# Windowed attention with a sink: heads one at a time against heads in pairs on the two row halves of TensorE

## The chip, the cores and the metric

The program runs on one core of a Trainium2 chip. The metric is the device time of one execution, in microseconds. Three executions of the kernel before took 3881.29 us in the median (3875.98 to 3884.08).

## The reference, cut to what matters

The program is a stack of several layers on 512 rows of 1024 columns. The change touches one mixer near its end: attention of 16 query heads over 4 key and value heads of width 64 (four query heads share one key head), with a window of 128 positions to either side, 256 context rows that every query sees, and one learned "sink" logit for each head that takes part in the softmax and is then dropped.

```python
def gqa_sink_attend(q, k, v, mask, sinks):
    qg = q.reshape(B, Q, GQA_KV_HEADS, GQA_GROUP, HEAD_DIM_2)
    s = jnp.einsum('bqkgd,bnkd->bkgqn', qg, k) * (HEAD_DIM_2 ** -0.5)
    s = jnp.where(mask, s, NEG_INF)
    p = jax.nn.softmax(jnp.concatenate([s, sink], axis=-1), axis=-1)[..., :-1]
    return jnp.einsum('bkgqn,bnkd->bqkgd', p, v)
```

Each block of 128 queries sees its own block of keys, its neighbours (masked to the window) and the context. Before it stand the products with the input weights and a rotation of queries and keys; behind it stand an output product and a feed-forward layer, which the change leaves alone.

## The kernel before, in words

The program is a row of stages. In a stage every engine runs its own list in order, and semaphores tie the lists together; `run` puts a barrier between stages. The stage in question is `mix_c` (from line 1789).

**Products.** The weights come as four slabs of 384 columns, one for each key head: four query heads (256 columns), the key (64) and the value (64). For each slab TensorE makes six products, one for each row tile: four tiles of x at 384 columns and two tiles of context at 128. A product is eight contraction steps of three matmuls each (`mm3`, lines 374 to 378: the high parts, and two cross terms with the low parts). ScalarE copies a product out of PSUM (lines 1897 to 1899), VectorE rotates queries and keys (`turn_angles`, lines 1502 to 1511), TensorE transposes the tile into `tr` (line 1846) and ScalarE copies it to `qT` (line 1905). The key is copied twice, so that it stands under both row halves: head 0 of a pair lies in rows 0 to 63, head 1 in rows 64 to 127.

**Attention.** A unit is one head on one tile of 128 queries, 16 units for a slab, 64 in all. It has four pieces:

- S: the scores, in blocks of 128 keys: four blocks for the first and the last tile, five for the two in the middle (line 1862, 64 rows of the array). Behind each neighbour block a bf16 matmul with an identity adds the window's mask (line 1864, 128 rows). The fp32 matmuls of S and W stand in the trace as two records each.
- X: VectorE finds the maximum (line 1954) and folds the sink in (1955, 1956); ScalarE takes the exponential with its row sum (1921) and that of the sink (1922).
- T: TensorE transposes the probabilities, four blocks into `tr` (1871), a fifth into the score bank (1875); VectorE copies the four (1951), ScalarE the fifth (1915).
- W: the product with the values, 64 columns a block, into `outp` (1883), scaled and copied out by ScalarE (1926).

An earlier mixer (`mix_ab`, line 1601) scores two heads for each of its units in its first half, one in rows 0 to 63 and one in rows 64 to 127, each in its own score bank with a matmul of 512 columns and one of 256; the program lists both matmuls of the one head before those of the other.

**The order.** `attended(16)` lists the pieces as S(t), T(t-1), X(t), W(t-2), and `spread` deals them over ten of the twelve steps of a slab; a step (`hp`) starts with half a product of the *next* slab. So a group of 16 units runs beside the six products of the next slab, the pipeline is filled and emptied in each group, and the last group (the fourth) has no products beside it. Scores, probabilities and transposed probabilities are held twice (`t % 2`).

```python
for j in range(-1, 4):
    for hp in range(12):
        ...
        for piece, v in plan.get(hp, ()) if j >= 0 else ():
```

**Slabs.** Weights are split into a high and a low part: ScalarE makes the high part of a piece of 1536 columns (line 334), VectorE the low part (341). The two pieces of the next slab are split behind the first two products of a group (`act_pump`, `dve_pump`). They are in-order work of these two engines like all the rest.

Of the kernel before, what the change touches and what calls it, by code (L numbers as in the profile page):

```python
# [11 lines left out]
ALU = mybir.AluOpType  # L12
# [116 lines left out]
def build(nc, A, out):  # L129
# [1658 lines left out]

    def mix_c(y):
# [3 lines left out]
        sinks = loc("sinks", [P, 16])  # L1793
        ring = loc("ring", [P, 3, 384])
# [6 lines left out]
        SC = HD2 ** -0.5  # L1801
        of = lambda c: slice(c * P, (c + 1) * P)
        WIDE = lambda t: 2 * (t // NT) + (0, 0, 1, 2)[t % NT]
        plan = spread(attended(16), 2, 12)
# [5 lines left out]
        def turned_tile(j, hp):  # L1810

            if hp == 1 and j >= 0:
                return NTC * j + NTC - 1
            return NTC * (j + 1) + (hp - 3) // 2 if hp % 2 and hp >= 3 and j + 1 < 4 else None
# [5 lines left out]
        def pe(e):  # L1820
            tr_busy = None
            for j in range(-1, 4):
                for hp in range(12):
                    if j + 1 < 4:
                        i, half, p = hp // 2, hp % 2, NTC * (j + 1) + hp // 2
                        if hp == 0:
                            wh, wl = pe_slab(e, "c")
                        if half == 0 and p >= 2:
                            e.wait_ge(*s_evac.at(p - 1))
                        ah, al = tile_of(i)  # L1830
                        c0 = 0 if i < NT else 256
                        for k in range(4 * half, 4 * half + 4):
                            t_ = mm3(e, proj_ps[p % 2][:, c0:384], (ah(k), al(k)), (wh[:, k, c0:384], wl[:, k, c0:384]), k == 0, k == KD - 1)
                        if half:
                            t_.then_inc(*s_prod.up())
                    n = turned_tile(j, hp)
                    if n is not None:
                        if n % NTC < NT:
                            e.wait_ge(*s_rot.at(NT * (n // NTC) + n % NTC + 1))
                        else:  # L1840
                            e.wait_ge(*s_evac.at(n + 1))
                        if tr_busy:
                            e.wait_ge(*tr_busy)
                        first = 0 if n % NTC < NT else 2
                        for m in range(first, 3):
                            t_ = e.transpose(tr_ps[:, of(m)], ring[:, n % 3, of(m)], ident[:, :])
                        t_.then_inc(*s_qkt.up())
                        tr_busy = s_qke.at(n + 1)
                    for piece, v in plan.get(hp, ()) if j >= 0 else ():
                        t, hh, i, b = 16 * j + v, v // NT, v % NT, j % 2  # L1850
                        blocks = blocks_of(i)
                        rows = slice(hh % 2 * HD2, (hh % 2 + 1) * HD2)
                        if piece == "S":
                            e.wait_ge(*s_qke.at(NTC * (j + 1)))
                            if t == 0:
                                e.wait_ge(*s_tab.at(1))
                            if t >= 2:
                                e.wait_ge(*s_ex.at(t - 1))
                                e.wait_ge(*s_pe2.at(WIDE(t - 1)))
                            for n_, m in enumerate(blocks):  # L1860
                                near = m < NT and m != i
                                t_ = e.matmul(score_ps[t % 2][:, of(n_)], qT[b][rows, hh // 2, of(i)], qT[b][rows, 2, of(m)], start=True, stop=not near)  # L1862
                                if near:
                                    t_ = e.matmul(score_ps[t % 2][:, of(n_)], identb[:, :], band[:, 0 if m < i else 1, :], start=False, stop=True)
                            t_.then_inc(*s_sc.up())
                        if piece == "T":
                            e.wait_ge(*s_ex.at(t + 1))
                            if tr_busy:
                                e.wait_ge(*tr_busy)
                            for c in range(4):  # L1870
                                t_ = e.transpose(tr_ps[:, of(c)], probs[t % 2][:, of(c)], ident[:, :])  # L1871
                            t_.then_inc(*s_pt1.up())
                            tr_busy = s_pe1.at(t + 1)
                            if len(blocks) == 5:
                                e.transpose(score_ps[t % 2][:, 768:896], probs[t % 2][:, of(4)], ident[:, :]).then_inc(*s_pt2.up())
                        if piece == "W":
                            e.wait_ge(*s_pe1.at(t + 1))
                            if len(blocks) == 5:
                                e.wait_ge(*s_pe2.at(WIDE(t + 1)))
                            if t:  # L1880
                                e.wait_ge(*s_fin.at(t))
                            for c, m in enumerate(blocks):
                                t_ = e.matmul(out_ps[:, 0:HD2], probsT[t % 2][:, of(c)], vN[b][:, m, :], start=(c == 0), stop=(c == len(blocks) - 1))
                            t_.then_inc(*s_pv.up())

        def act(e):
            for j in range(-1, 4):
                for hp in range(12):
                    if j + 1 < 4:
                        i, half, p, nb = hp // 2, hp % 2, NTC * (j + 1) + hp // 2, (j + 1) % 2  # L1890
                        if hp == 0:
                            act_slab(e)
                        if half:
                            ps, row = proj_ps[p % 2], ring[:, p % 3, :]
                            e.wait_ge(*s_prod.at(p + 1))
                            if i < NT:
                                e.activation(row[:, 0:256], ps[:, 0:256], ACT.Copy)
                            e.activation(row[:, 256:384].rearrange("p (a c) -> p a c", a=2), ps[:, 256:320].unsqueeze(1).to_broadcast([P, 2, HD2]), ACT.Copy)
                            e.activation(vN[nb][:, i, :], ps[:, 320:384], ACT.Copy).then_inc(*s_evac.up())
                            act_pump(e)  # L1900
                    n = turned_tile(j, hp)
                    if n is not None:
                        first = 0 if n % NTC < NT else 2
                        e.wait_ge(*s_qkt.at(n + 1))
                        e.activation(qT[n // NTC % 2][:, first:3, of(n % NTC)], tr_ps[:, first * P:384].rearrange("p (m t) -> p m t", t=P),  # L1905
                                     ACT.Copy).then_inc(*s_qke.up())
                    for piece, v in plan.get(hp, ()) if j >= 0 else ():
                        t, hh, i = 16 * j + v, v // NT, v % NT
                        w = P * len(blocks_of(i))
                        head, stats = 4 * j + hh, ustat(t)  # L1910
                        if piece == "T" and w > 512:
                            e.wait_ge(*s_pt2.at(WIDE(t + 1)))
                            if t >= 2:
                                e.wait_ge(*s_pv.at(t - 1))
                            e.activation(probsT[t % 2][:, 512:640], score_ps[t % 2][:, 768:896], ACT.Copy).then_inc(*s_pe2.up())
                        if piece == "X":
                            e.wait_ge(*s_nm.at(t + 1))
                            if t >= 2:
                                e.wait_ge(*s_pt1.at(t - 1))
                                e.wait_ge(*s_pt2.at(WIDE(t - 1)))  # L1920
                            e.activation(probs[t % 2][:, 0:w], score_ps[t % 2][:, 0:w], ACT.Exp, bias=stats[:, 1:2], scale=SC, accum_out=stats[:, 2:3]).then_inc(*s_ex.up())
                            e.activation(stats[:, 4:5], sinks[:, head:head + 1], ACT.Exp, bias=stats[:, 1:2]).then_inc(*s_snk.up())
# [4 lines left out]

        def dve(e):
            e.wait_ge(*d_tab.now())
            e.tensor_copy(band[:, :, :].rearrange("p a k -> p (a k)"), bandf).then_inc(*s_tab.up())  # L1930
            e.wait_ge(*s_tab.at(1))
            for j in range(-1, 4):
                for hp in range(12):
# [323 lines left out]
```

## Time and profile before

| | us |
|---|---|
| median of three executions | 3881.29 |
| lowest, highest | 3875.98, 3884.08 |
| the profiled execution | 3871.83 |
| its span | 3870.1 |
| of it the first product of `mix_c` to the last W of the last unit | 2968.97 to 3386.90 |
| TensorE busy in the span | 3326.2 (86%) |
| VectorE, ScalarE busy | 1729.1 (45%), 1199.7 (31%) |

A row of a timeline gives the start in microseconds of the span, how long the merged instructions kept the engine, the engine, the line and the operation, the tile written and those read, the shape and the count; in brackets the idle time of the engine before it, and what ended it. Matmuls are pipelined: the next may start before the end of the one before, so the distance of two starts is the cost of the first. "PEclk" is the granted share of TensorE's full clock (2.4 GHz; 0.5 is 1.2 GHz).

### The profile page before, as it was taken

The page shows a single profiled execution, that of the slowest core. Times are in us where ns is not written, and L with a number is a line of the kernel's source. Part 1 is how long each engine was busy: PE and PEld are TensorE (multiplying, and loading weights), DVE is VectorE, ACT ScalarE, POOL GpSimd, SP SyncE. Part 2 cuts the span into 40 slices and gives each one's busy share as a digit, 9 for nine tenths or more (in the row PEclk, how much of TensorE's full clock was granted, in tenths as well). Part 3 has the DMA queues.
Part 4 walks back from the last instruction along what each step waited for, and adds up shares of the span by engine and source line. Part 5 has one row for each costly group of instructions (what it writes and reads, how often), then busy time and mean ns, then how long its engine had stood idle before and what let it go on. Part 6 is the DMA issues. An engine that isn't in the chain of part 4 may idle for free. (4 is left out here: it accounts for less than half of the span.)

```text
span 3870.1 us, 49764 instructions
## 1 busy us (share of the span) xinstructions
PE 3326.2 (86%) x19880; PEld 2942.7 (76%) x19880; DVE 1729.1 (45%) x3474; ACT 1199.7 (31%) x2324; POOL 341.6 (9%) x250
## 2 busy tenths in 40 slices
PE   7999996888787768877788997999997898979997
PEld 6888886787666568766677696888886787877776
DVE  5555554444667644354544334323334444343333
ACT  3333332453333236233333223121122333222222
POOL 0000000000444400000000010101101000011111
PEclk9999998999998889989899787999998888589999
DMA  4222220312555532210011001221121000012322
GB/s 133 66 66 58 66 60 31 93 66 79 158 158 138 148 110 66 80 35 25 25 31 43 15 29 33 68 63 58 60 80 34 17 17 17 0 42 87 98 85 79
DMA packets 400629, 253.20 MB, mean 65 GB/s; under 512 B 22289, under 2 KB 385937, under 8 KB 400401
## 3 DMA queue, kind: packets, MB, share of 16 engines
q1 hardware_dynamic: 399760, 246.36, 21.7%
q0 software_dynamic: 640, 3.67, 0.3%
q8 instruction: 159, 2.61, 0.3%
q14 instruction: 70, 0.57, 0.0%
HBM read 247.89 MB, written 2.10 MB: 65 GB/s over the span
## 5 line engine op out<-in xcount | busy, mean ns | idle before, releaser
L341 DVE TENSOR_TENSOR slab_lo<-raw,slab_hi 128x1536 fp32r<-128x1536 f32 (+2 forms) x276 | 435.1, 1591 | 448.3 <-ACT slab_hi L334 447.7
L376 PE MATMUL proj<-slab_hi,hx_hi 128*128 128x384 f32 (+1 forms) x1664 | 595.2, 358 | 32.5 <-DVE o_lo L465 10.4
L377 PE MATMUL proj<-slab_lo,hx_hi 128*128 128x384 f32 (+1 forms) x1664 | 566.0, 340 | 0.0
L378 PE MATMUL proj<-slab_hi,hx_lo 128*128 128x384 f32 (+1 forms) x1664 | 564.5, 339 | 0.0
L334 ACT ACTIVATE slab_hi<-raw 128x1536 fp32r<-128x1536 f32 (+2 forms) x276 | 348.7, 1289 | 410.9 <-PE scores L378 220.5
L376 PEld LDWEIGHTS proj<-slab_hi,hx_hi 128*128 128x128 f32 x1664 | 331.2, 199 | 41.3 <-DVE o_lo L465 10.9
L377 PEld LDWEIGHTS proj<-slab_lo,hx_hi 128*128 128x128 f32 x1664 | 330.8, 199 | 0.6
L378 PEld LDWEIGHTS proj<-slab_hi,hx_lo 128*128 128x128 f32 x1664 | 328.6, 197 | 0.0
L376 PE MATMUL proj<-hx_hi,slab_hi 128*128 128x512 f32 x480 | 200.7, 418 | 3.3 <-DVE hx_lo L436 1.8
L377 PE MATMUL proj<-hx_lo,slab_hi 128*128 128x512 f32 x480 | 192.1, 400 | 0.0
L378 PE MATMUL proj<-hx_hi,slab_lo 128*128 128x512 f32 x480 | 191.9, 400 | 0.0
L1377 POOL TENSOR_TENSOR b_kd<-b_kT,b_E 128x512 f32<-128x512 f32 x56 | 88.5, 1580 | 975.8 <-ACT b_E L1196 975.8
L1498 POOL TENSOR_TENSOR x<-x,f_gtmp 128x512 f32<-128x512 f32 x64 | 98.9, 1546 | 850.0 <-DVE f_gtmp L1494 850.0
L1601 PE MATMUL scores<-ab_qkT 64*128 64x256 f32 (+1 forms) x320 | 112.7, 598 | 43.9 <-issue 37.6
L1154 PE MATMUL scores<-b_qd,b_kd 128*128 128x128 f32 x448 | 75.6, 320 | 81.7 <-DVE b_qd L1294 53.2
L1154 PEld LDWEIGHTS scores<-b_qd,b_kd 128*128 128x128 f32 x448 | 64.4, 221 | 96.7 <-DVE b_qd L1294 55.3
L2108 ACT ACTIVATE f_gh<-f_hs 128x512 fp32r<-128x512 f32 x66 | 37.0, 561 | 313.5 <-DVE f_hs L2121 313.5
L378 PE MATMUL scores<-hx_hi,slab_lo 128*128 128x512 f32 x336 | 130.7, 389 | 0.0
L376 PE MATMUL scores<-hx_hi,slab_hi 128*128 128x512 f32 x336 | 130.7, 389 | 0.0
L377 PE MATMUL scores<-hx_lo,slab_hi 128*128 128x512 f32 x336 | 130.7, 389 | 0.0
L1862 PE MATMUL scores<-c_qT 64*128 64x128 f32 x576 | 128.8, 350 | 0.6 <-ACT c_qT L1905 0.4
L1951 DVE COPY c_probsT<-tr 128x512 f32<-128x512 f32 x64 | 44.3, 692 | 167.0 <-PE tr L1871 167.0
(519 smaller groups left out, 7240.0 us busy)
## 6 DMA issues: line engine op xcount, KB each, us to landing
raw<-in_ada_w SPq DMA_DIRECT2D x96, 512.0 KB, 4.2
raw<-in_ffn_w SPq DMA_DIRECT2D x176, 256.0 KB, 3.4
raw<-in_w_in_a SPq DMA_DIRECT2D x146, 256.0 KB, 3.5
raw<-in_ffn_w SPq DMA_DIRECT2D x24, 768.0 KB, 5.3
raw<-in_w_in_b SPq DMA_DIRECT2D x50, 256.0 KB, 3.7
raw<-in_w_in_ab SPq DMA_DIRECT2D x48, 256.0 KB, 3.5
raw<-in_w_in_a SPq DMA_DIRECT2D x10, 768.0 KB, 5.1
raw<-in_w_in_b SPq DMA_DIRECT2D x10, 768.0 KB, 4.7
```

The source lines that it names most:

```text
L334: e.activation(hi, src, ACT.Copy).then_inc(*s_hi.up())
L341: e.tensor_tensor(lo, src, hi.bitcast(F32), ALU.subtract).then_inc(*s_lo.up())
L376: e.matmul(dst, lh, rh, start=first, stop=False)
L377: e.matmul(dst, lh, rl, start=False, stop=False)
L378: return e.matmul(dst, ll, rh, start=False, stop=last)
L1154: t = e.matmul(bank[:, of(c)], k_[:, of(c)], q_[:, of(c)], start=True, stop=True)
L1377: e.tensor_tensor(kd[n % 3][:, :], kT[b][:, :], E[n % 2][:, :], ALU.mult).then_inc(*s_kd.up())
L1498: e.tensor_tensor(dst, dst, gtmp[:, n % 2, 0:dst.shape[-1]], ALU.add).then_inc(*s_gad.up())
L1601: t_ = e.matmul(sc[:, c0:c0 + cw], qkT[b][rows, 0, of(i)], qkT[b][rows, 1, k0 + c0:k0 + c0 + cw], start=True, stop=True)
L1862: t_ = e.matmul(score_ps[t % 2][:, of(n_)], qT[b][rows, hh // 2, of(i)], qT[b][rows, 2, of(m)], start=True, stop=not near)
L1951: e.tensor_copy(probsT[t % 2][:, 0:512], tr_ps[:, :]).then_inc(*s_pe1.up())
L2108: e.activation(gh[:, n, c0:c0 + width], h_, ACT.Copy).then_inc(*s_th.up())
```

## The change

A unit is now a pair of heads on one tile: 32 pairs. Of each pair, head `a` uses rows `64a` to `64a + 63` of the array, score buffer `a`, `probs[a]` and `probsT[a]`. Work goes by a clock of quarters: a quarter is two contraction steps (six matmuls) of a product, and quarters 24 to 95 carry the products of slabs 1 to 3. Pair `n` is scored at quarter `25 + 3n`, its probabilities are turned at `27 + 3n`, and it is weighed at `28 + 3n`, behind the scores of the next pair. Pairs run on over the ends of slabs.

- S: the neighbour blocks of a head are one matmul of 256 or 384 columns, the context one of 256; the two heads' matmuls stand next to each other, and all masks come behind them. The mask is still added block by block.
- T: all transposes of head `a` go back into score buffer `a`, over the scores. VectorE copies head 0's, ScalarE head 1's. The next pair's scores wait for both copies (`s_pe1`, `s_pe2`).
- W: both heads' products, one behind the other, in the two column halves of `outp`.
- The maximum, its scaling and the sink are folded with one instruction less for a head (`unsink` holds the negated sinks); the sum with the sink and the reciprocal are made for two heads at once, behind the copy.
- The two pieces of the next slab are split at quarters 8 and 16 of a slab, at the end of the step.

```diff
+        UNITS = 32
+        half = lambda a: slice(a * HD2, (a + 1) * HD2)
-        plan = spread(attended(16), 2, 12)
+        def scored_at(g):
+            return (g - 25) // 3 if g >= 25 and (g - 25) % 3 == 0 else None
+        def turned_at(g):
+            return (g - 27) // 3 if g >= 27 and (g - 27) % 3 == 0 and (g - 27) // 3 < UNITS else None
...
+        CLOCK = range(26 + 3 * UNITS)
...
+            for g in CLOCK:
+                p, i, quarter = g // 4, g // 4 % NTC, g % 4
...
+                    for k in range(2 * quarter, 2 * quarter + 2):
+                        t = mm3(e, proj_ps[p % 2][:, c0:384], (ah(k), al(k)), (wh[:, k, c0:384], wl[:, k, c0:384]), k == 0, k == KD - 1)
...
+                n = turned_at(g)
+                if n is not None:
+                    e.wait_ge(*s_ex.at(2 * n + 2))
+                    for a, done in ((0, s_pt1), (1, s_pt2)):
+                        for c in range(len(blocks_of(n % NT))):
+                            t = e.transpose(score_ps[a][:, of(c)], probs[a][:, of(c)], ident[:, :])
+                        t.then_inc(*done.up())
+                n = scored_at(g)
+                if n is not None and n < UNITS:
...
+                        e.wait_ge(*s_pe1.at(n))
+                        e.wait_ge(*s_pe2.at(n))
+                    for a in range(2):
+                        e.matmul(score_ps[a][:, w0:512], qT[b][half(a), pair, of(i)], qT[b][half(a), 2, near[0] * P:(near[-1] + 1) * P], start=True, stop=False)
+                    for a in range(2):
+                        e.matmul(score_ps[a][:, 512:768], qT[b][half(a), pair, of(i)], qT[b][half(a), 2, S:S + CTX], start=True, stop=True)
+                    for a in range(2):
+                        for m in near:
+                            if m != i:
+                                c0 = w0 if m < i else 512 - P
+                                t = e.matmul(score_ps[a][:, c0:c0 + P], identb[:, :], band[:, 0 if m < i else 1, :], start=False,
+                                             stop=(m == near[-1] or near[-1] == i))
+                        t.then_inc(*s_sc.up())
+                if n is not None and n:
+                    n -= 1
...
+                    for a in range(2):
+                        for c, m in enumerate(blocks):
+                            t = e.matmul(out_ps[:, half(a)], probsT[a][:, of(c)], vN[b][:, m, :], start=(c == 0), stop=(c == len(blocks) - 1))
...
         def dve(e):
...
+                    if g % 4 == 3 and i < NT:
+                        e.wait_ge(*s_evac.at(p + 1))
+                        turn_angles(e, ring[:, p % 3, :].rearrange("p (h c) -> p h c", c=HD2), i, 6, tmp)
...
+                    e.tensor_copy(probsT[0][:, 0:w], score_ps[0][:, 0:w]).then_inc(*s_pe1.up())
...
+                        step(e, e.reduce_max(stats[:, 0:1], score_ps[a][:, 768 - w:768], AX.X))
+                        e.tensor_scalar(stats[:, 1:2], stats[:, 0:1], -SC, unsink[:, head:head + 1], ALU.mult, ALU.min).then_inc(*s_nm.up())
+                if p < 4 * NTC and g % 24 in (8, 16):
+                    dve_pump(e)
```

## Rows read from the trace of the kernel before

**Rows 1.** The head of the profile's page.
```profile
span 3870.1 us, 49764 instructions
```

**Rows 2.** Busy time by stretch, PEclk near the end: groups one to four.
```profile
2996.32:3091.72 95.40, 85.58 (x545) 75.98 (x544) 40.71 (x114) 31.40 (x99) 0.00 (x0) 0.88 0.07 18
3091.72:3191.02 99.30, 90.53 (x545) 80.75 (x544) 40.70 (x114) 29.87 (x96) 0.00 (x0) 0.84 0.05 17
3191.02:3289.70 98.68, 88.86 (x544) 79.17 (x544) 40.71 (x114) 29.87 (x96) 0.00 (x0) 0.86 0.05 17
3289.70:3386.90 97.20, 95.96 (x386) 81.73 (x386) 30.49 (x96) 22.13 (x73) 0.00 (x0) 0.50 0.00 0
```

**Rows 3.** TensorE's waits in the four groups: us, times, longest.
```profile
PE tr L1871 <- ACT c_probs L1921: 24.6, 10, 5.1
```

**Rows 4.** TensorE's timeline in the first group, clock full.
```profile
3069.39 0.71 PE L1862 MATMUL scores<-c_qT 64*128 64x128 f32 x4
...
3070.82 0.66 PE L1871 MATMUL tr<-ident,c_probs 128*128 128x128 f32 x4
3071.32 1.23 PE L1883 MATMUL outp<-c_v,c_probsT 128*128 128x64 f32 x10
3072.48 0.48 PE L1862 MATMUL scores<-c_qT 64*128 64x128 f32 x2
...
3074.49 0.66 PE L1871 MATMUL tr<-ident,c_probs 128*128 128x128 f32 x4
```

**Rows 5.** TensorE's timeline in the fourth group, clock at half.
```profile
3362.63 0.79 PE L1862 MATMUL scores<-c_qT 64*128 64x128 f32 x2
...
3366.11 1.11 PE L1871 MATMUL tr<-ident,c_probs 128*128 128x128 f32 x4
...
3375.07 0.79 PE L1862 MATMUL scores<-c_qT 64*128 64x128 f32 x2
...
3377.60 1.11 PE L1871 MATMUL tr<-ident,c_probs 128*128 128x128 f32 x4
```

**Rows 6.** TensorE's timeline in an earlier mixer: both heads (x8), one head (x4).
```profile
1762.41 0.33 PE L377 MATMUL proj<-slab_lo,hx_hi 128*128 128x384 f32 x1
1762.58 0.34 PE L378 MATMUL proj<-slab_hi,hx_lo 128*128 128x384 f32 x1
1762.88 1.57 PE L1601 MATMUL scores<-ab_qkT 64*128 64x512 f32 x8
1768.97 2.94 PE L1601 MATMUL scores<-ab_qkT 64*128 64x512 f32 x8 [4.53 <-issue]
1771.84 0.46 PE L376 MATMUL proj<-slab_hi,hx_hi 128*128 128x384 f32 x1
...
2140.05 1.55 PE L1601 MATMUL scores<-ab_qkT 64*128 64x512 f32 x4
```

**Rows 7.** VectorE's instruction groups by form, four groups: busy us, mean ns | idle.
```profile
L1951 DVE COPY c_probsT<-tr 128x512 f32<-128x512 f32 x64 | 44.3, 692 | 167.0 <-PE tr L1871 167.0
L1954 DVE TENSOR_REDUCE stat<-scores 128x1 f32<-128x640 f32 x32 | 26.1, 815 | 0.0
...
L341 DVE TENSOR_TENSOR slab_lo<-raw,slab_hi 128x1536 fp32r<-128x1536 f32 x6 | 10.6, 1759 | 47.3 <-ACT slab_hi L334 47.3
...
L1508 DVE TENSOR_TENSOR c_tmp<-c_ring,s_sin 128x192 f32<-128x192 f32 x24 | 7.5, 353 | 9.8 <-ACT c_v L1899 9.8
L1510 DVE TENSOR_TENSOR c_ring<-c_ring,s_cos 128x384 f32<-128x384 f32 x12 | 6.7, 558 | 0.4
```

**Rows 8.** ScalarE's instruction groups by form, the same stretch.
```profile
L1921 ACT ACTIVATE c_probs<-scores,stat 128x640 f32<-128x640 f32 x32 | 25.4, 794 | 82.1 <-DVE stat L1956 82.1
...
L1921 ACT ACTIVATION_READ_ACCUMULATOR c_probs<-scores,stat 128x1 f32 x64 | 12.3, 193 | 0.0
L334 ACT ACTIVATE slab_hi<-raw 128x1536 fp32r<-128x1536 f32 x6 | 9.0, 1498 | 0.0
...
L1897 ACT ACTIVATE c_ring<-proj 128x256 f32<-128x256 f32 x12 | 4.5, 378 | 24.9 <-PE proj L378 24.9
```

More of the change, by code:

```diff
@@ L1793, in mix_c @@
         sinks = loc("sinks", [P, 16])
+        unsink = loc("unsink", [P, 16])
         ring = loc("ring", [P, 3, 384])
@@ L1820, in pe @@
         def pe(e):
[L1821 to L1884, printed above, removed]
@@ L1886, in act @@
-        def act(e):
[L1887 to L1922, printed above, removed]
-                        if piece == "W":
-                            e.wait_ge(*s_pv.at(t + 1))
-                            e.wait_ge(*s_rd.at(t + 1))
-                            e.activation(y[:, i, head * HD2:(head + 1) * HD2], out_ps[:, 0:HD2], ACT.Copy, scale=stats[:, 3:4]).then_inc(*s_fin.up())
@@ new lines, in act @@
+        def act(e):
+            for g in CLOCK:
+                p, i = g // 4, g // 4 % NTC
+                if p < 4 * NTC:
+                    if g % 24 == 0:
+                        act_slab(e)
+                    if g % 4 == 3:
+                        ps, row = proj_ps[p % 2], ring[:, p % 3, :]
+                        e.wait_ge(*s_prod.at(p + 1))
+                        if i < NT:
+                            e.activation(row[:, 0:256], ps[:, 0:256], ACT.Copy)
+                        e.activation(row[:, 256:384].rearrange("p (a c) -> p a c", a=2), ps[:, 256:320].unsqueeze(1).to_broadcast([P, 2, HD2]), ACT.Copy)
+                        e.activation(vN[p // NTC % 2][:, i, :], ps[:, 320:384], ACT.Copy).then_inc(*s_evac.up())
+                m = tile_turned_at(g)
+                if m is not None:
+                    first = 0 if m % NTC < NT else 2
+                    e.wait_ge(*s_qkt.at(m + 1))
+                    e.activation(qT[m // NTC % 2][:, first:3, of(m % NTC)], tr_ps[:, first * P:384].rearrange("p (m t) -> p m t", t=P),
+                                 ACT.Copy).then_inc(*s_qke.up())
+                n = turned_at(g)
+                if n is not None:
+                    w = P * len(blocks_of(n % NT))
+                    e.wait_ge(*s_pt2.at(n + 1))
+                    if n:
+                        e.wait_ge(*s_pv.at(n))
+                    e.activation(probsT[1][:, 0:w], score_ps[1][:, 0:w], ACT.Copy).then_inc(*s_pe2.up())
+                n = scored_at(g)
+                if n is not None and n < UNITS:
+                    w = P * len(blocks_of(n % NT))
+                    for a in range(2):
+                        stats = ustat(n)[:, 4 * a:4 * a + 4]
+                        e.wait_ge(*s_nm.at(2 * n + a + 1))
+                        e.activation(probs[a][:, 0:w], score_ps[a][:, 768 - w:768], ACT.Exp, bias=stats[:, 1:2], scale=SC, accum_out=stats[:, 2:3]).then_inc(*s_ex.up())
+                    for a in range(2):
+                        stats = ustat(n)[:, 4 * a:4 * a + 4]
+                        head = 4 * (n // 8) + 2 * (n // NT % 2) + a
+                        t = e.activation(stats[:, 0:1], sinks[:, head:head + 1], ACT.Exp, bias=stats[:, 1:2])
+                    t.then_inc(*s_snk.up())
+                if n is not None and n:
+                    n -= 1
+                    head, stats = 4 * (n // 8) + 2 * (n // NT % 2), ustat(n)
+                    e.wait_ge(*s_pv.at(n + 1))
+                    e.wait_ge(*s_rd.at(n + 1))
+                    for a in range(2):
+                        t = e.activation(y[:, n % NT, (head + a) * HD2:(head + a + 1) * HD2], out_ps[:, half(a)], ACT.Copy, scale=stats[:, 4 * a + 3:4 * a + 4])
+                    t.then_inc(*s_fin.up())
+                if p < 4 * NTC and g % 24 in (8, 16):
+                    act_pump(e)
@@ L1928, in dve @@
         def dve(e):
             e.wait_ge(*d_tab.now())
+            e.tensor_scalar(unsink[:, :], sinks[:, :], -1.0, None, ALU.mult)
             e.tensor_copy(band[:, :, :].rearrange("p a k -> p (a k)"), bandf).then_inc(*s_tab.up())
             e.wait_ge(*s_tab.at(1))
[L1932 to L1960 removed]
```

94 lines of the change are left out of this document (62 added, 32 removed).

## The prediction

> **What bounds the kernel now.** The page's head gives a span of 3870.1 us [rows 1]; the execution took 3871.8, so 1.7 us lie around it, and it stands 9.5 us under the median of the three runs. I carry the sum to the execution and add the difference at the end. The table of stretches comes next [rows 2]. Three groups of units take 95.4, 99.3 and 98.7 us, 97.8 in the mean. TensorE is busy for 90% of such a group while VectorE has 41 us and ScalarE 30 to 31. The fourth, with no products, takes 97.2 at a granted clock of 0.50 throughout, TensorE busy for 96.0. Together they are 390.6 us, and TensorE is the bound. What keeps a group from being shorter is shown by two columns. Idle time: TensorE waits 24.6 us for exponentials, 10 times and up to 5.1 us at once [rows 3]; that is before the transposes, and in each group the pipeline is filled anew. And the clock: 0.88, 0.84 and 0.86 mean that 24, 32 and 28% of the time went at 1.2 GHz, so 11.4, 15.9 and 13.8 us were lost to it, 13.7 in the mean. The fourth group is at the lower level for all its time, though TensorE is hardly ever idle in it: scores, transposes and value products alone do not bring the clock back.
>
> **Scores, at the full clock.** From the first score matmul to the first transpose a unit of four blocks takes 70.82 - 69.39 = 1.43 us, one of five 74.49 - 72.48 = 2.01 [rows 4]. A group has eight of each: 27.5 us. After the change the shapes are those of an earlier mixer: 64 rows, 512 and 256 columns a head. There one head takes 1.55 us as four records, and both heads, on the two row halves, 1.57 as eight [rows 6]. So a pair costs what one head costs. By columns (two records each, 2 x 768 in the row) the pair with 384 + 256 columns takes 1.57 x 1280/1536 = 1.31 us, that with 256 + 256 takes 1.05. The masks are still 128 columns each, four or two for a pair. Two fp32 records and one mask make up the 0.58 us between the two kinds of unit; ten records of W take 72.48 - 71.32 = 1.16 [rows 4], so two records take 0.23 and a mask with its two changes of shape 0.35. Side by side, only the first and last change shape: between 0.11 (a record) and 0.35 each; I take 0.14, near the low end, because all but the ends follow one of their own kind. So 1.87 and 1.33 us, 12.8 a group of four pairs of each: **14.7 us less**. Bounds: masks at 0.35 give back 5 us, no overlap of the halves 4 x (1.31 + 1.05) = 9.4.
>
> The Trainium skill has a rule against this sum: "TensorE: Matmul & The Clock Gate", Part 3, The mechanism, says that matmuls keep strict program order in their starts and ends. In the earlier mixer the program lists all of one head's matmuls before the other's, so by the rule hardly anything would overlap there, and eight records in 1.57 us say otherwise. In the changed order the rule would leave one record of the second half uncovered, some 13 us less gain in all (a record of 384 or 256 columns a pair, 4 x 0.65 in each of three groups and twice that in the fourth); the row decides for me.
>
> **Products, transposes, values.** The number of matmuls of T and W is unchanged: no gain, no loss. A switch from product to scores costs 0.30 - 0.17 = 0.13 us more than a product matmul [rows 6]. Two runs of quarters in every three make 16 interruptions a group against 12: **+0.5 us**. VectorE's and ScalarE's shorter lists are worth nothing by themselves, since both are covered by TensorE; without that cover they appear as the waits below. The split of a slab moves from behind the first two products to quarters 8 and 16; the loads that SP issues when a low part frees a buffer start some 15 to 30 us later, and with the DMA engines 5 to 7% busy [rows 2] and 8 quarters or more until the next slab is used, that is covered.
>
> **Waits that go.** Pairs run over the ends of slabs, so the three fills disappear, 24.6/3 = **8.2 us a group**.
>
> **Waits that come.** There is one score buffer a head. S(n+1) waits for the copies of T(n), and only one quarter stands between, 6 x 0.17 = 1.04 us. The copy of 640 columns is 0.69 x 640/512 = 0.87 us [rows 7]: covered by a quarter of x, 0.2 to 0.3 short behind a quarter of context. Two kinds of work are queued ahead of that copy.
> - The rotation. Twice in eight pairs a product ends in the quarter of T. ScalarE's three copies come first (the longest is 0.38 [rows 8], together some 0.65, an estimate), then VectorE's rotation, 2 x 0.35 and 2 x 0.56 [rows 7], 1.8 us, then the copy of a narrow pair, 0.69: 3.1 us. TensorE has eight transposes, 0.9, and a quarter: 1.8 to 2.1. Wait 1.3, twice.
> - The split of a piece, twice in eight pairs, at quarters 8 and 16. Behind a pair's scores: two maxima (0.82 each) and the second exponential (0.79 + 0.19) make about 3.0 us; then sinks and outputs, about 0.9; the split's high part 1.50 on ScalarE; its low part 1.76 on VectorE; the copy 0.87. That is 8.0 us [rows 7, 8]. TensorE has W of 1.8 to 2.3, three quarters of 0.7 to 1.1, ten transposes of 1.1 and a turned tile: 5.4 to 6.4. Wait 2.7 at the one and 1.6 at the other.
>
> With 0.9 for the context quarters: **+7.8 us a group**. Between S and T the softmax has W and two quarters as cover, 1.8 + 2 x 0.7 = 3.2 us at the least, so I count nothing there.
>
> **The clock.** Nothing in the trace shows this order of work. Bounds: no loss at all (-13.7 a group), or all at 1.2 GHz (the slow rival). The group now has four waits over 1.2 us where it had about three, but product quarters stand on both sides of most scores. I take 13.7 + 3 = 16.7: **+3 us**, nearest to what the groups show now [rows 2].
>
> **The fourth group**, at half clock: units take 66.11 - 62.63 = 3.48 and 77.60 - 75.07 = 2.53 us [rows 5], eight of each, 48.1. Both heads of the earlier mixer take 2.94 at this level [rows 6] (its next matmul starts 2.87 after it): 2.45 and 1.96 by columns, with masks of 0.28 each 3.57 and 2.52, 24.4 for eight pairs. 23.7 less; eight copies of 0.7 to 0.9 that nothing covers, +6.6; 0.6 for small things: **-16.5 us**. W takes twice 1.8 to 2.3 and covers the softmax.
>
> **Sum.** A group with products: -14.7 + 0.5 - 8.2 + 7.8 + 3 = -11.6, three times -34.8; the fourth -16.5: -51.3. The execution: 3871.8 - 51.3 = 3820.5; the median 3881.3 - 51.3 = **3830 us**.
>
> **Rivals.**
> 1. *The halves do not overlap in this order.* The sum loses 3 x 9.4 and, at half clock, 4 x (2.45 + 1.96) = 17.6: 46 us, which leaves a gain of 5, 3876 us. Against it: [rows 6]. For it: the two heads' matmuls alternate here by twos, another order than in the row, where one head's stand all before the other's.
> 2. *Slower: the chain of a pair sets the pace and the clock stays down.* Scores, maxima, exponentials, transposes, copy and the next scores are one chain in one buffer; every wait makes TensorE emptier, and at 1.2 GHz the S, T and W of a group take what the fourth group will, 97.2 - 16.5 = 81 us, with the quarters at twice their full-clock pace (six matmuls of 0.34 sixteen times, of 0.23 eight times, the second taken as a W record) 44 us more, less some 6 of covered copies: 119 a group, 3 x 119 + 81 - 390.6 = +47, 3928 us. It decides where a group passes 97.8 + 16.5/3 = 103 us, that is when about two thirds of it go at 1.2 GHz, against 24 to 32% now. For it: the fourth group stays at half clock with TensorE full [rows 2]. Against: the quarters, which are what the first three groups have and the fourth lacks. The Trainium skill, "TensorEngine Tiling (Array Packing)", PSUM Bottleneck, says that tiling speeds up TensorE and not the emptying of PSUM, which may then bind; that is this rival's first half, and the 24.6 us of waits agree that it can [rows 3].
> 3. *The full clock holds* through the three groups, since wide scores on both halves and quarters alternate: 3 x 16.7 = 50 us more, 3780 us.
>
> **Chances.** The forecast 0.72; no overlap 0.10 (its time is about the bound between faster and same); the slow clock 0.10; the full clock 0.08. A measurement of this kernel can tell 0.2%, 7.8 us. Faster: 0.72 + 0.08 and a fraction of the no-overlap case, 0.82; same 0.07; slower 0.11. The range goes from between the forecast and rival 3, 3790, which takes in a clock loss four fifths smaller, to rival 1's 3876, which takes in masks at 0.35 (3 x 5 + 10 = 25 us) together with a clock loss 7 us a group larger. Rival 2 and the end of rival 3 stay outside.
>
> **What would show it.** Right: score matmuls in pairs whose x8 takes about what x4 takes; groups of 84 to 88 us and a fourth near 81; no waits of 5 us, instead waits before the scores for `probsT`, the longest at the splits; 24 to 35% at half clock. Wrong: score records one behind the other (rival 1), PEclk under 0.7 in the first three groups (rival 2), or over 0.95 (rival 3).

## The result, and the profile after

The changed kernel takes 3758.8 us in the median of four runs (3747.6 to 3761.7), beside 3882.7 for the kernel before on the same chip: a ratio of 0.9679, 95% interval 0.9655 to 0.9702. It gains 124 us where 51 were forecast; the time lies 31 us below the range.

The profiled execution took 3758.97. The head of its page, and its stretches ahead of, in and behind the changed stage (busy us of TensorE, its weight loads, VectorE, ScalarE and GpSimd, then PEclk, DMA share and GB/s):

```profile
span 3757.2 us, 48691 instructions
```
```profile
0.00:2981.07 2981.07, 2516.18 (x15722) 2246.55 (x15745) 1389.53 (x2791) 961.08 (x1794) 278.97 (x206) 0.92 0.24 70
2981.07:3273.78 292.71, 255.74 (x1848) 230.65 (x1848) 131.81 (x298) 131.22 (x383) 0.00 (x0) 0.95 0.08 23
3273.78:3757.00 483.22, 434.32 (x1969) 363.74 (x1968) 176.18 (x226) 117.48 (x147) 62.69 (x44) 0.95 0.26 78
```

The stage took 417.9 us before (2968.97 to 3386.90) and takes 292.7 now: 125.2 less, about the whole gain of 124. What lies ahead of it is 12 us longer in the second of these two executions, though the change doesn't touch it; so the runs below are compared by the stage as well as by the time.

In the stage, the filling and the four groups of eight pairs, each from its first score matmul; they answer to [rows 2]:

```profile
2981.07:3009.59 28.52, 28.52 (x171) 28.12 (x171) 10.87 (x20) 8.92 (x25) 0.00 (x0) 0.90 0.23 60
3009.59:3080.37 70.78, 63.12 (x447) 56.97 (x446) 32.72 (x74) 32.63 (x95) 0.00 (x0) 0.93 0.08 24
3080.37:3152.47 72.10, 64.72 (x463) 58.74 (x462) 32.73 (x74) 32.55 (x96) 0.00 (x0) 0.93 0.07 23
3152.47:3221.12 68.65, 59.60 (x451) 53.39 (x451) 32.72 (x74) 32.43 (x96) 0.00 (x0) 0.98 0.07 24
3221.12:3273.78 52.66, 39.77 (x320) 33.43 (x320) 22.78 (x56) 24.69 (x72) 0.00 (x0) 1.00 0.00 1
```

The fourth group is the surprise: 0.50 before, 1.00 now, and 52.7 us instead of the 81 forecast. The other three take 70.5 in the mean (86 forecast), at 0.93 to 0.98. TensorE's waits in the four groups, which answer to [rows 3] (us, times, longest):

```profile
PE scores L1881 <- DVE c_probsT L1972: 17.3, 9, 2.5
PE scores L1881 <- ACT c_probsT L1928: 7.2, 10, 0.9
PE scores L1867 <- ACT c_probs L1935: 6.7, 9, 1.2
PE scores L1881 <- issue: 3.9, 3, 1.3
```

The waits of 5.1 us for exponentials are gone. In their place the next scores wait for the copies, as forecast: 1.3 and 1.4 at the rotations, 1.83 and 2.51 at the splits, once each in every group with products; 6.3 of the 6.7 us and 6.7 of the 7.2 lie in the fourth group. TensorE's timeline for a wide pair and for a narrow one, at full clock (they answer to [rows 4]):

```profile
3025.00 0.92 PE L1881 MATMUL scores<-c_qT 64*128 64x384 f32 x4
3025.75 0.60 PE L1883 MATMUL scores<-c_qT 64*128 64x256 f32 x4
3026.28 0.40 PE L1888 MATMUL scores<-c_band,identb 128*128 128x128 bf16 x4
3026.51 2.40 PE L1900 MATMUL outp<-c_v,c_probsT 128*128 128x64 f32 x20
...
3246.49 0.70 PE L1881 MATMUL scores<-c_qT 64*128 64x256 f32 x4 [0.78 <-ACT c_probsT L1928]
3247.00 0.63 PE L1883 MATMUL scores<-c_qT 64*128 64x256 f32 x4
3247.56 0.28 PE L1888 MATMUL scores<-c_band,identb 128*128 128x128 bf16 x2
3247.68 0.50 PE L1900 MATMUL outp<-c_v,c_probsT 128*128 128x64 f32 x3
```

From the first score to the first W a pair takes 1.51 or 1.19 us (1.87 and 1.33 forecast). Four masks take 3026.51 - 3026.28 = 0.23 where I had 4 x 0.14. And the clock, around the longest wait of the first group, in stretches cut where it changes:

```profile
3049.00:3058.42 9.42, 7.99 (x70) 7.11 (x67) 4.65 (x12) 5.05 (x12) 0.00 (x0) 1.00 0.01 2
3058.42:3061.92 3.50, 0.99 (x8) 0.78 (x8) 2.64 (x4) 1.06 (x4) 0.00 (x0) 1.00 0.18 19
3061.92:3072.16 10.24, 10.24 (x53) 9.73 (x49) 3.05 (x7) 2.76 (x9) 0.00 (x0) 0.50 0.20 70
3072.16:3080.37 8.21, 8.07 (x63) 7.24 (x62) 2.65 (x7) 4.25 (x14) 0.00 (x0) 1.00 0.02 3
```

TensorE stands still from 3058.42 to 3060.93, the clock falls a microsecond later and is back after 10.2 us. In this profile it falls once in each of the three groups with products, always behind this wait, for 10.2, 10.2 and 3.4 us.

### The profile page after: what moved, and what is told of

It is laid out like the page before. It is cut to its first block and busy times, and to the rows that moved or that the text cites. A ratio compares the mean times of both kernels' runs of the same rounds, so it can differ in the third digit from the quotient of the medians.

```text
span 3757.2 us, 48691 instructions
## 1 busy us (share of the span) xinstructions
PE 3206.2 (85%) x19537; PEld 2840.9 (76%) x19560; DVE 1697.5 (45%) x3315; ACT 1209.8 (32%) x2324; POOL 341.7 (9%) x250
## 5 line engine op out<-in xcount | busy, mean ns | idle before, releaser
L376 PEld LDWEIGHTS proj<-slab_hi,hx_hi 128*128 128x128 f32 x1664 | 329.1, 198 | 40.1 <-DVE o_lo L465 10.9
L1737 DVE COPY ab_probsT<-tr 128x512 f32<-128x512 f32 (+1 forms) x72 | 43.3, 601 | 165.4 <-PE tr L1611 165.4
L1601 PEld LDWEIGHTS scores<-ab_qkT 64*128 64x128 f32 x320 | 49.3, 224 | 86.5 <-issue 80.6
```

Source lines behind the costliest of these rows:

```text
L376: e.matmul(dst, lh, rh, start=first, stop=False)
L1601: t_ = e.matmul(sc[:, c0:c0 + cw], qkT[b][rows, 0, of(i)], qkT[b][rows, 1, k0 + c0:k0 + c0 + cw], start=True, stop=True)
L1737: e.tensor_copy(probsT[t % 2][:, 0:min(w, 512)], tr_ps[:, 0:min(w, 512)]).then_inc(*s_pe1.up())
```

## The experiments

Two theories of the clock. **T1**: with scores on both halves at once TensorE holds the full clock and gets it back in a stretch without products, where with scores one head after the other it doesn't. **T2**: without products the level stays as it is; the fourth group keeps the level at which it is entered, and only the old order drained the pipeline ahead of it. The kernel before ran between 3873.5 and 3878.1 us in the median beside these runs.

**Heads apart.**
```diff
                     for a in range(2):
                         e.matmul(score_ps[a][:, w0:512], qT[b][half(a), pair, of(i)], qT[b][half(a), 2, near[0] * P:(near[-1] + 1) * P], start=True, stop=False)
-                    for a in range(2):
                         e.matmul(score_ps[a][:, 512:768], qT[b][half(a), pair, of(i)], qT[b][half(a), 2, S:S + CTX], start=True, stop=True)
-                    for a in range(2):
                         for m in near:
```


> The changed kernel with one head's scores and masks listed before the other head's; same matmuls, same sizes. The masks use all 128 rows and stand between the heads, so the second head can not start beside the first. In the changed kernel one head's four records take 1.25 us in a wide pair and about 0.9 in a narrow one, beside the other head's. If the overlap of the halves is worth that: 1.0 to 1.25 us a wide pair and 0.7 to 0.9 a narrow one, 16 of each, 27 to 35 us on 3758.8: 3786 to 3794, groups at full clock as before it. Theory T1 (scores on both halves at once are what keeps TensorE at the full clock where no product stands): the fourth group falls to half clock as well, some 26 us more, about 3815. If the order doesn't matter at all: 3759.

3812.8 us in the median, four runs that lie far apart (3779.8 to 3831.5); the stage took 340.6 us in the profile. A wide pair on TensorE's timeline, and the fourth group, cut where the clock first falls and where it first comes back:

```profile
3010.71 0.88 PE L1881 MATMUL scores<-c_qT 64*128 64x384 f32 x2 [1.31 <-issue]
3011.43 0.59 PE L1882 MATMUL scores<-c_qT 64*128 64x256 f32 x2
3011.95 0.28 PE L1886 MATMUL scores<-c_band,identb 128*128 128x128 bf16 x2
3012.17 0.91 PE L1881 MATMUL scores<-c_qT 64*128 64x384 f32 x2
3012.92 0.59 PE L1882 MATMUL scores<-c_qT 64*128 64x256 f32 x2
3013.44 0.28 PE L1886 MATMUL scores<-c_band,identb 128*128 128x128 bf16 x2
3013.57 0.39 PE L1898 MATMUL outp<-c_v,c_probsT 128*128 128x64 f32 x2
```
```profile
3239.68:3263.39 23.71, 20.81 (x130) 15.60 (x130) 10.33 (x24) 10.07 (x29) 0.00 (x0) 1.00 0.00 1
3263.39:3290.69 27.30, 25.73 (x97) 20.07 (x95) 7.26 (x19) 8.09 (x26) 0.00 (x0) 0.50 0.00 1
3290.69:3314.88 24.19, 21.70 (x96) 18.59 (x96) 5.93 (x15) 7.10 (x19) 0.00 (x0) 0.64 0.00 1
```

A wide pair now takes 2.86 us: a second head costs 1.35. And the fourth group, entered at full clock, falls out of it with TensorE fuller than in the changed kernel (20.81 of 23.71 us busy, no wait over 0.9). In its last 24 us the full clock comes back twice, for 3.4 us each time. T2 allows neither the fall nor the returns; T1 allows the fall, and it has to be put more narrowly: one head at a time the full clock can come back, but it doesn't stay. That the median lies at T1's 3815 says little, with executions from 3780 to 3832.

**Masks last.** Scores head by head, as in the earlier mixer, all masks behind both.
```diff
                     for a in range(2):
...
-                    for a in range(2):
                         e.matmul(score_ps[a][:, 512:768], qT[b][half(a), pair, of(i)], qT[b][half(a), 2, S:S + CTX], start=True, stop=True)
                     for a in range(2):
                         for m in near:
```


> As the run before, but all masks stand behind both heads, so the four wide score matmuls of one head are listed before the four of the other, as in the earlier mixer [rows 6]. If a half may run ahead of the other whatever the order listed: the pairs take 1.5 and 1.2 us as in the changed kernel, 3759 within 6. If starts keep the listed order: only the end of one head's and the beginning of the other's overlap, half or more of the 27 to 35 us comes back: 3775 or more.

3760.6 us (3753.7 to 3772.9): as the changed kernel. A wide pair:

```profile
3013.73 0.92 PE L1881 MATMUL scores<-c_qT 64*128 64x384 f32 x4 [1.27 <-issue]
3014.45 0.64 PE L1882 MATMUL scores<-c_qT 64*128 64x256 f32 x4
3015.02 0.40 PE L1887 MATMUL scores<-c_band,identb 128*128 128x128 bf16 x4
3015.25 0.39 PE L1899 MATMUL outp<-c_v,c_probsT 128*128 128x64 f32 x2
```

Four records of 384 columns take 0.92 us where the two of one head alone took 0.88: the second head's near matmul ran beside the first head's, ahead of the first head's context matmul, which stands before it in the list. So what the run before lost was not its order of heads but the 128-row masks between them. In this profile the clock fell 0.4 us into the fourth group, and came back inside it, without products, which is against T2 too:

```profile
3222.23:3243.15 20.92, 19.26 (x88) 15.49 (x88) 6.32 (x15) 6.40 (x18) 0.00 (x0) 0.51 0.00 1
3243.15:3280.93 37.78, 28.95 (x234) 24.72 (x233) 16.43 (x42) 18.51 (x54) 0.00 (x0) 1.00 0.00 1
```

**The old scores in the new order.**
```diff
                     for a in range(2):
...
+                        for c, m in enumerate(blocks_of(i)):
+                            c0, masked = w0 + c * P, m < NT and m != i
+                            t = e.matmul(score_ps[a][:, c0:c0 + P], qT[b][half(a), pair, of(i)], qT[b][half(a), 2, of(m)], start=True, stop=not masked)
+                            if masked:
+                                t = e.matmul(score_ps[a][:, c0:c0 + P], identb[:, :], band[:, 0 if m < i else 1, :], start=False, stop=True)
```


> The changed order of work with the score matmuls of the kernel before: 128 columns each, one head after the other, each mask behind its block. By the units of the kernel before a pair takes 2 x 2.01 or 2 x 1.43 us at full clock against 1.51 and 1.19: 16 x 2.51 + 16 x 1.67 = 67 us more, 3826, if the clock holds as in the changed kernel. T2 (the fourth group keeps the clock at which it is entered, and it is entered full because no drain stands ahead of it): the fourth group stays at full clock, 54.6 + 17 = 71 us, 3826. T1 (the wide scores keep the clock up): the fourth group goes to half clock and takes 54.6 + 17 + 30 = about 100 us, and the groups with products lose more too: 3855 to 3880.

3853.8 us (ratio 0.9958, 0.9938 to 0.9979), the stage 396.3: the new order, with its shorter lists on VectorE and ScalarE, is worth some 20 us by itself. The third group, with products, and the fourth:

```profile
3177.29:3276.50 99.21, 94.84 (x531) 85.09 (x531) 33.28 (x74) 33.66 (x96) 0.00 (x0) 0.73 0.05 17
3276.50:3372.62 96.12, 89.51 (x400) 77.02 (x400) 23.51 (x56) 25.58 (x72) 0.00 (x0) 0.53 0.00 1
```

Here the clock had fallen 43 us ahead of the fourth group, in the third. A group that is entered at half clock and hardly leaves it is what both theories expect, so its 96 us and the time near T1's 3855 don't part them. For T1 is that the third group loses more too, at 0.73 against 0.98 in the changed kernel.

**A stall in the fourth group.**
```diff
                         e.wait_ge(*s_sc.at(2 * n + a + 1))
+                        if n == 24 and a == 0:
+                            e.wait_ge(s_rot.sem, s_rot.n)
+                            for _ in range(16):
+                                step(e, e.tensor_scalar(tmp[:, :], tmp[:, :], 1.0, None, ALU.mult))
```


> The changed kernel with 16 dependent VectorE operations on the free scratch row put ahead of the first maximum of the fourth group, which lets TensorE run dry for some 6 us there; nothing else is changed. The stall itself costs 6 to 8. T2 (without products the clock stays at the level at which it stands, and scores, transposes and values can't bring it back): the clock falls at the stall and stays at half for the rest of the group, which then takes about 81 us and the stall: 27 to 34 us more, 3786 to 3793. T1 (wide scores on both halves bring the full clock back): it is full again one or two pairs later, 3767 to 3772.

3758.4 us (two runs); the stage 301.4, 8.7 more than in the changed kernel. The times don't show these 9 us, since the work ahead of the stage varies by as much; the stage does. The wait itself, and the fourth group to the clock's return and from there:

```profile
PE scores L1867 <- ACT c_probs L1935: 7.2, 1, 7.2
```
```profile
3207.49:3228.71 21.22, 13.28 (x71) 11.25 (x72) 10.99 (x28) 5.59 (x17) 0.00 (x0) 0.60 0.00 1
3228.71:3269.86 41.15, 31.06 (x250) 26.04 (x249) 17.54 (x45) 19.24 (x55) 0.00 (x0) 1.00 0.00 1
```

The clock fell during the wait and came back 17 us later, 10.9 us after TensorE had work again, with no product in sight, and stayed for the 41 us that were left: T2 is out. In the stage T1's 8 to 13 us hold.

**The old scores in the fourth group alone.**
```diff
...
+                    if n >= 24:
+                        for a in range(2):
+                            for c, m in enumerate(blocks_of(i)):
...
+                    else:
                         for a in range(2):
...
```


> The changed kernel, with the old scores (128 columns, head after head) in the fourth group alone, so that this group is entered at full clock. Eight pairs cost 4 x 2.51 + 4 x 1.67 = 16.7 us more at full clock. T2 (it keeps the level at which it is entered): 54.6 + 16.7 = 71 us at full clock. T1 (scores one head after the other leave TensorE too little at work): it falls to half clock within the group without a long wait before it, and the group takes 85 to 104 us, the whole 3790 to 3808.

3796.8 us (3788.3 to 3803.8); the fourth group takes 97.2 us at 0.52. Cut where the clock changes, from its fall on:

```profile
3219.71:3240.19 20.48, 19.70 (x88) 16.98 (x87) 5.61 (x13) 5.70 (x17) 0.00 (x0) 0.50 0.00 1
3240.19:3243.61 3.42, 2.54 (x18) 1.82 (x17) 0.53 (x4) 0.70 (x1) 0.00 (x0) 1.00 0.00 0
3243.61:3316.20 72.59, 67.64 (x293) 58.76 (x292) 17.38 (x42) 19.21 (x54) 0.00 (x0) 0.50 0.00 1
```

It fell at 3219.7, behind a wait of 0.9 us for a copy of a tile and hardly a microsecond into its first pair, so "no long wait" is right, though the old scores had barely begun. Beside the masks-last run it is the plain comparison: a fall in the same place, and in both the full clock again 20.5 us later. With scores side by side it stayed to the end of the group, 37.8 us; without, it fell again after 3.4 us and stayed at half for the 72.6 us that were left.

**Wide scores in the old order.** The kernel before, with 384 or 256 near columns and 256 context columns in one matmul each, masks behind, one head at a time.
```diff
-                            for n_, m in enumerate(blocks):
...
+                            e.matmul(score_ps[t % 2][:, w0:512], qT[b][rows, hh // 2, of(i)], qT[b][rows, 2, near[0] * P:(near[-1] + 1) * P], start=True, stop=False)
+                            e.matmul(score_ps[t % 2][:, 512:768], qT[b][rows, hh // 2, of(i)], qT[b][rows, 2, S:S + CTX], start=True, stop=True)
+                            for m in near:
...
```


> The kernel before with only the shape of the scores changed: 384 or 256 near columns and 256 context columns in one matmul each, masks behind them, but still one head at a time in the old order. One head of a wide pair takes 1.25 us to its masks in the changed kernel, so a unit with five blocks about 1.3 instead of 2.01 and one with four 0.95 instead of 1.43: 9.4 us less a group at full clock, 18.8 in the fourth at half clock, 47 in all: 3830 or a little above, the fills and waits as before. T1 (both halves at once are needed to bring the clock back): the fourth group stays at 0.50, some 79 us. Its rival, that the wide matmul alone does it: the fourth group is mostly at full clock, 40 us less, about 3790.

3842.1 us (ratio 0.991, 0.988 to 0.994), the stage 390.1. The fourth group:

```profile
3265.40:3351.44 86.04, 85.16 (x304) 65.57 (x304) 30.43 (x96) 21.61 (x71) 0.00 (x0) 0.50 0.00 1
```

Wide matmuls alone save 36 us, where 47 were expected, and leave the fourth group at half clock (86 us, not 79).

**The splits behind the copies.**
```diff
-                if p < 4 * NTC and g % 24 in (8, 16):
+                if p < 4 * NTC and g % 24 in (6, 15):
                     act_pump(e)
...
-                if p < 4 * NTC and g % 24 in (8, 16):
+                if p < 4 * NTC and g % 24 in (9, 18):
                     dve_pump(e)
```


> The changed kernel with only the two splits of a slab moved: the high part on ScalarE to the ends of quarters 6 and 15, the low part on VectorE to those of 9 and 18, behind the copies that the next scores wait for. Takes away the waits of 1.83 and 2.51 us in each of three groups, 13.0 us. If it is the wait of 2.51 that costs the clock (each fall in the changed kernel stands behind one): the 24 us at half clock go too, 12 more, in all 25: 3734. If the waits of 1.3 to 1.4, which stay, bring the clock down as well: 13 and a little, about 3746.

3731.5 us (3728.8 to 3735.0); the stage 275.4, 17.3 less than in the changed kernel, so the other 10 us of the median lie outside it. The first group, and the fourth:

```profile
3000.57:3062.45 61.88, 58.36 (x447) 52.12 (x446) 32.71 (x74) 32.76 (x95) 0.00 (x0) 1.00 0.10 27
...
3188.40:3248.14 59.74, 49.78 (x320) 41.24 (x320) 22.76 (x56) 24.94 (x72) 0.00 (x0) 0.80 0.00 1
```

All three groups with products are at 1.00 and take 62 to 63 us: here the waits of 1.3 to 1.4, which stay, don't bring the clock down. This time it fell in the fourth group, with scores side by side: at its start for 20.5 us and once more for 3.4, which made the group 7.1 us longer. The three groups before it are 23.7 us shorter together, of the 25 expected.

**And the rotation behind the copy.**
```diff
-                    if g % 4 == 3 and i < NT:
-                        e.wait_ge(*s_evac.at(p + 1))
-                        turn_angles(e, ring[:, p % 3, :].rearrange("p (h c) -> p h c", c=HD2), i, 6, tmp)
                 n = turned_at(g)
...
+                if p < 4 * NTC and g % 4 == 3 and i < NT:
+                    e.wait_ge(*s_evac.at(p + 1))
+                    turn_angles(e, ring[:, p % 3, :].rearrange("p (h c) -> p h c", c=HD2), i, 6, tmp)
                 if p < 4 * NTC and g % 24 in (9, 18):
                     dve_pump(e)
```


> The run before, and VectorE's rotation of a finished row moved behind the copy (and the maxima) of its quarter, so that the waits of 1.3 and 1.4 us in each of three groups go as well: 8 us. No wait over 1.2 us is left in the groups with products, they run at full clock throughout: 13.0 + 8.1 + 12 = 33 us less than the changed kernel, about 3726, with groups of 65 us. If the clock falls without these waits too: 3738.

3715.9 us (3713.6 to 3717.9), ratio 0.9587 (0.9560 to 0.9614); the stage 260.1. The groups:

```profile
3002.31:3061.27 58.96, 58.07 (x447) 52.09 (x447) 32.71 (x74) 32.77 (x95) 0.00 (x0) 1.00 0.10 28
3061.27:3121.35 60.08, 59.66 (x463) 53.95 (x463) 32.72 (x74) 32.67 (x96) 0.00 (x0) 1.00 0.09 27
3121.35:3181.24 59.89, 57.77 (x452) 52.09 (x451) 32.71 (x74) 32.67 (x96) 0.00 (x0) 1.00 0.08 27
3181.24:3233.90 52.66, 39.79 (x320) 33.44 (x320) 22.76 (x56) 24.71 (x72) 0.00 (x0) 1.00 0.00 1
```

Full clock throughout. The groups of 65 us in what was expected were a slip (70.5 - 4.3 - 2.7 - 4 is 59.5); the stage is 32.6 us shorter than in the changed kernel, as expected, and the other 10 us of the median lie outside it (2973.8 us ahead of the stage against 2981.1, and another run of the kernel before).

**A wait for each head's exponential.**
```diff
-                    e.wait_ge(*s_ex.at(2 * n + 2))
                     for a, done in ((0, s_pt1), (1, s_pt2)):
+                        e.wait_ge(*s_ex.at(2 * n + 1 + a))
```


> The run with splits and rotation moved, and TensorE's wait for the exponentials taken per head: the first head's transposes start when its own exponential is done. In the fourth group of that run TensorE waits 6.7 us for exponentials, 9 times; the first head's four or five transposes (0.45 to 0.56 us) go into that wait: 8 x 0.5 = 4 us less, 3712. If the copy of the second head, which the next scores wait for, is what ends last: that copy starts when the second head's transposes end, and these start as early as its exponential lets them, so the gain stays; if the clock falls because the work is spread thinner: 3720 to 3730.

3713.6 us (3708.9 to 3717.0), ratio 0.9582 (0.9562 to 0.9603). The fourth group:

```profile
3180.75:3229.49 48.74, 40.61 (x320) 32.98 (x320) 22.78 (x56) 24.57 (x72) 0.00 (x0) 1.00 0.00 1
```

3.9 us less than in the run before, as expected; the times of the two can't be told apart. Both beat the kernel before and the changed one.

## Why the prediction was wrong

**The step that failed: the clock.** I took 16.7 us lost in each group with products, and half clock in the whole fourth group, because "scores, transposes and value products alone do not bring the clock back". That holds nearly for scores one head at a time: the old scores, with masks among them, in the new order or only at its end, and the wide ones in the old order, left the fourth group at 0.50 to 0.53, and with heads apart it was at 0.70; where the full clock came back in these runs, it went again after 3.4 us. It doesn't hold with both halves at work: in the stall run, the masks-last run and the run with the splits moved the clock came back among scores, transposes and values alone and stayed for 17 us or more. The fourth group is where this weighs most: 81 against 52.7, 28 us. Not all of that is the clock. The masks-last run had 20.5 us of this group at half clock and took 6.0 longer for it, the run with the splits moved 23.9 and 7.1: 0.3 us for each us at half clock. By that a group wholly at half clock would take some 75 us (an estimate), so the clock is worth some 22 of the 28. In the groups with products 10.2, 10.2 and 3.4 us at half clock lose 5.1, 5.1 and 1.7, 12.7 less than forecast in the mean, 38 in all. Together some 60 of the 74 us by which the profiled stage was missed (417.9 - 51.3 = 366.6 against 292.7). The rows of the old groups were not "nearest": rival 3 had the right direction, but I moved its clock in the first three groups alone and left the fourth at half.

**Scores.** The mechanism held (a pair costs what one head costs), the masks were mis-sized: four side by side take 0.23 us, not 0.56. Pairs of 1.51 and 1.19 instead of 1.87 and 1.33 make 4 x 0.36 + 4 x 0.14 = 2.0 us a group, 6 for the three at full clock. At half clock the masks were mis-sized too. A wide pair of the masks-last run, in its fourth group:

```profile
3230.16 1.66 PE L1881 MATMUL scores<-c_qT 64*128 64x384 f32 x4 [0.78 <-ACT c_probsT L1927]
...
3233.00 3.62 PE L1899 MATMUL outp<-c_v,c_probsT 128*128 128x64 f32 x16
```

That is 2.84 us where I had 3.57, 3 us in four pairs. The narrow ones, by one that began at full clock (1.82, not 2.52), add some 2: together most of the other 6 in the fourth group.

**Waits.** Both kinds came in their places and sizes: 1.3 and 1.4 (forecast 1.3) at the rotation, 1.83 and 2.51 (1.6 and 2.7) at the splits; the fills went. In the fourth group one kind was missing from the sum: 6.3 us for exponentials, 8 times. I had W cover the softmax, and at the half clock that I assumed it does: the masks-last run has no such wait in its 20.5 us at half clock. At full clock it doesn't. What I did not see is that the waits at rotation and split could be avoided at no cost: moving both behind the copy takes 33 us off the stage (292.7 to 260.1), some 21 in waits and 12 in clock.

**Rival 1** (no overlap in this order) fell: four records take what two take, in either listed order. The Trainium skill's rule in "TensorE: Matmul & The Clock Gate", Part 3, The mechanism, of strict program order in starts, does not describe the two row halves here; in the masks-last run one half's matmul runs ahead of one of the other half that is listed before it. **Rival 2** (slow clock) fell with the clock: the groups take 68.7 to 72.1 us, far from the 103 at which it would have decided, and the 24.6 us of waits that were named for it went with the fills.

**What each part is worth**, by medians against the kernel before beside each: the order alone 20 us, wide matmuls alone 36, both with the heads apart 61, with the halves at once 124 (113 with the masks-last list, beside another run of the kernel before). The first two nearly add up to the third (20 + 36 = 56, 61 measured, from executions 52 us apart); the halves add some 50 to 60, and 340.6 - 292.7 = 48 in the profiled stage. With the heads apart, that stage has 16 x (1.35 + 1.12) = 40 us more of scores (a narrow pair takes 2.31 against 1.19), some 16 less of waits, which the second head covers, and 82 us at half clock in its groups against 24, at most 29 us lost, if half of that time is. These make 53, 5 more than the 48 measured. So about half of what the halves bring in the stage, 24 to 29 us, comes through the clock; that is an estimate from one profile.

**Left open.** Why the clock fell at the start of the fourth group in three profiles (masks last, splits moved, old scores last) and not in the changed kernel's, behind the same waits of 0.9 and 0.8 us, and why the same waits cost 10.2 us at half clock in one group and 3.4 in the next: the runs don't settle it. In the stall run, whose first three groups are those of the changed kernel, the clock fell behind the wait of 1.83 as well in two of them, for 6.8 us. Nor do they part the number of rows at work from the time that a score takes, since scores side by side change both; why the full clock stays with them is open.

## What to carry to other kernels

Two matmuls of half the rows, side by side, can be worth more than the time they save: here they also decided whether the full clock, once it was back, stayed in a stretch without products. So price the clock of a stretch by rows of work of the *new* kind, and where there are none, put the full clock and the half into the forecast as two cases of equal standing. Behind a change that puts one buffer in a chain, look at what is queued ahead of the copy that frees it: order on VectorE and ScalarE was worth 33 us here at no cost.

## What the runs showed of the hardware that was not expected

- A busy TensorE isn't a fast one: 95.96 of 97.20 us busy at a granted clock of 0.50 in the old fourth group [rows 2], 39.77 of 52.66 at 1.00 in the new one.
- Matmuls on different row halves run at once even when the list has all of one half's first; a matmul on all 128 rows between them ends that (2.86 us against 1.51 a wide pair).
- With heads apart the clock rose and fell several times in one group, and four executions spread over 52 us, with a mean granted clock of 0.922 in the fastest and 0.906 in the slowest; the two kernels whose profile shows full clock in all four groups spread over 8 (five executions) and 4 (four).
